# Another order of the first panels of a two-layer network's kernel, with 24 unread products at its end

## What was changed

In layer 1 the FoX value panels are now panels 0 and 1 and the latent ones 2 and 3; the first comes in four quarters of 128 rows, the second in two halves. SP, not ScalarE, loads the positions and the vectors (norm gains, convolution, biases), after panel 5. The last half of x is split before the second panel and no longer between its halves. The sums, the square root and the scaling of the latents' norm move behind panel 3, and their transposes behind the first feature panel. The first products wait for the high part of x and only the third for the low one. Behind the last product TensorE makes 24 more that nothing reads. Layer 2 keeps its order.

```diff
+        def chunk_at(l, chunk):
+            return (A_AT, FV_AT)[chunk] if l > 0 else (FV_AT, A_AT)[chunk]
...
+        def first_panel(k):
+
+            return view(panel_raw(0, 0), 4, 512)[:, k:k + 1, :], weight_rows(w_in, 0, P * k, P, C_FV, 512)
...
+            for k in range(4):
+                dst, src = first_panel(k)
+                sp.dma_start(dst, src).then_inc(s_quarter_in[k] if k < 3 else loaded[slot_of(0, 0, NLO)], 16)
             load_x(1, 0)
             load_x(0, 1)
             load_x(1, 1)
...
+            first_half, second_half = halves(0, 1)
+            sp.dma_start(*first_half).then_inc(s_third_in, 16)
+            sp.dma_start(*second_half).then_inc(loaded[slot_of(0, 1, NLO)], 16)
...
+                    if (l, p) == (0, NLO - 1):
+                        sp.wait_ge(s_setup, 1)
+                        sp.dma_start(pos_row[:], positions.partition_broadcast(P)).then_inc(s_in, 16)
+                        sp.dma_start(pos_col[:], positions.rearrange("a (t p) -> p (a t)", p=P),
+                                     allow_slow_non_contiguous=True).then_inc(s_in, 16)
+                        for dst, src in vector_loads(0):
+                            sp.dma_start(dst, src).then_inc(s_vecs, 16)
...
-            def first_token_panel():
+            def first_value_panel():
...
                 for t in range(NT):
-                    pe.wait_ge(s_x_lo_ready, t + 1)
                     for k in range(4):
-                        if t == 0 and k == 2:
+                        if t == 0 and k == 3:
                             turn_x(0, 0, 1, (0,))
...
+                        tok, dst = slice(P * t, P * t + P), ps[:, B_TOK[1][t], :]
+                        if k == 0:
+                            pe.wait_ge(s_x_hi_ready, t + 1)
+                        pe.matmul(dst, xt_hi[:, k, tok], whi[:, k, :], start=k == 0, stop=False)
+                        pe.matmul(dst, xt_hi[:, k, tok], wlo[:, k, :], start=False, stop=False)
+                        if k == 0:
+                            pe.wait_ge(s_x_lo_ready, t + 1)
+                        ins = pe.matmul(dst, xt_lo[:, k, tok], whi[:, k, :], start=False, stop=False)
...
+            def products_behind_last():
+
+                halves_of = w_hi[:, 0, :].bitcast(BF16)
+                left, left_half = xt_hi[:, 0, 0:P], xt_hi[:, 0, :].bitcast(BF16)[:, 0:P]
+                unread = ps[:, B_UP[0], :]
+                for _ in range(4):
+                    pe.matmul(unread, left, w_hi[:, 0, 0:512], start=True, stop=True)
+                for _ in range(4):
+                    pe.matmul(unread, left_half, halves_of[:, 0:512], start=True, stop=True)
+                for _ in range(4):
+                    pe.matmul(unread, left, w_hi[:, 0, 0:1024:2], start=True, stop=True)
+                for _ in range(4):
+                    pe.matmul(unread, left, w_hi[:, 0, 0:1].broadcast_to([P, 512]), start=True, stop=True)
+                for _ in range(4):
+                    pe.matmul(unread[:, 0:T], left_half, halves_of[:, 0:T], start=True, stop=True)
+                for _ in range(4):
+                    pe.matmul(unread[0:HD, 0:T], left[:, 0:HD], w_hi[:, 0, 0:T], start=True, stop=True)
...
-                    first_token_panel()
-                    second_token_panel()
-                    token_panel(l, 1, 0)
-                    token_panel(l, 1, 1)
+                    first_value_panel()
+                    second_value_panel()
+                    token_panel(l, 0, 0)
+                    token_panel(l, 0, 1)
                     turn_vectors(l)
...
-                latents(l)
+                if l > 0:
+                    latents(l)
                 feature_panel(l, FQ_AT)
+                if l == 0:
+                    latents(l)
                 feature_panel(l, FQ_AT + 1)
...
                     x_hi(l, 0, 1, (0,))
                     x_hi(l, 0, 0, (1,))
+                    x_hi(l, 0, 1, (1,))
                     for half, cols in enumerate(PANEL_HALVES):
...
                         if half == 0:
                             ins.then_inc(s_third_hi, 1)
-                            x_hi(l, 0, 1, (1,))
...
-                    act.dma_start(pos_row[:], positions.partition_broadcast(P)).then_inc(s_in, 16)
...
                     split_hi(l, 2)
-                    load_vectors(l)
...
-                    if p == 2:
+                    if p == (2 if l > 0 else 3):
                         act.wait_ge(s_latent_squares, at("latent_squares", l, 1))
...
                     x_lo(l, 0, 0, 1)
+                    x_lo(l, 0, 1, 1)
                     for half, cols in enumerate(PANEL_HALVES):
...
                         if half == 0:
                             ins.then_inc(s_third_lo, 1)
-                            x_lo(l, 0, 1, 1)
...
-                    if p == 1:
+                    if p == (1 if l > 0 else 3):
                         rms_sums(l)
-                    if p == 2:
+                    if p == 2 and l > 0:
                         rms_scale(l)
...
                     if p == FV_AT + 1:
                         forget_logits(l)
+                        if l == 0:
+                            rms_scale(l)
```

More of the change, by code:

```diff
@@ L231, in build_program @@
         s_in = ctx.enter_context(nc.semaphore("inputs_loaded"))
-        s_first_in = ctx.enter_context(nc.semaphore("first_quarter_loaded"))
-        s_second_in = ctx.enter_context(nc.semaphore("second_quarter_loaded"))
+        s_quarter_in = [ctx.enter_context(nc.semaphore(f"first_panel_quarter_loaded{n}")) for n in range(3)]
         s_third_in = ctx.enter_context(nc.semaphore("second_panel_half_loaded"))
@@ L261, in is_early, with is_latent, chunk_rank @@
             return l > 0 and p in EARLY
+        def chunk_at(l, chunk):
+            return (A_AT, FV_AT)[chunk] if l > 0 else (FV_AT, A_AT)[chunk]
+        def is_latent(l, p):
+            return chunk_at(l, 0) <= p <= chunk_at(l, 0) + 1
+        def chunk_rank(l, chunk):
+            return chunk_at(l, chunk) // 2 + 1
         def turn_of(l, p):
@@ L427, in build_program @@
         N_CONST = 3
-        PANEL_HALVES = (slice(0, 2 * ZW), slice(2 * ZW, 4 * ZW))
-        FIRST_PARTS = [slice(ZW * i, ZW * i + ZW) for i in range(4)]
+        PANEL_HALVES = (slice(0, 1024), slice(1024, 2048))
+        FIRST_PARTS = [slice(512 * i, 512 * i + 512) for i in range(4)]
         N_VECS = 7
@@ L436, in panel_raw @@
                 return early_raw[:, p - A_AT, :]
-            return raw[:, slot_of(l, p, NLO), FIRST_SHIFT if p in EARLY else 0:]
+            return raw[:, slot_of(l, p, NLO), FIRST_SHIFT if is_latent(l, p) else 0:]
         def panel_lo(l, p):
@@ L442, in panel_lo @@
                 return early_lo[:, p - A_AT, :]
-            return w_lo[:, slot_of(l, p, NLO), FIRST_SHIFT if p in EARLY else 0:]
+            return w_lo[:, slot_of(l, p, NLO), FIRST_SHIFT if is_latent(l, p) else 0:]
         def panel_hi(l, p):
@@ L448, in panel_hi @@
                 return early_hi[:, p - A_AT, :]
-            return w_hi[:, slot_of(l, p, NHI), FIRST_SHIFT if p in EARLY else 0:]
+            return w_hi[:, slot_of(l, p, NHI), FIRST_SHIFT if is_latent(l, p) else 0:]
         def turned(i):
@@ L522, in loads @@
         def loads(l, p):
-            if (l, p) == (0, A_AT + 1):
+            if (l, p) in ((0, 0), (0, 1)):
                 return 1
-            if p in (A_AT, A_AT + 1):
-                return len(TOK_COLS) + (1 if (l, p) != (0, 0) else 0)
+            if is_latent(l, p):
+                return len(TOK_COLS) + 1
             return {KEYS_AT: 3, UQ_AT: 4}.get(p, 2)
@@ L550, in cut @@
                         (view(s, k, ncol, a), weight_rows(w, l, r0 + a * P, (k - a) * P, c0, ncol))]
-            if p in (A_AT, A_AT + 1):
-                r0, panel = 512 * (p - A_AT), view(s, 4, ZW)
+            if is_latent(l, p):
+                r0, panel = 512 * (p - chunk_at(l, 0)), view(s, 4, ZW)
                 (c, n), *rest = TOK_COLS
@@ L561, in halves @@
                 return pieces
-            if p in (FV_AT, FV_AT + 1):
-                return cut(w_in, 512 * (p - FV_AT), 4, C_FV, 512)
+            if chunk_at(l, 1) <= p <= chunk_at(l, 1) + 1:
+                return cut(w_in, 512 * (p - chunk_at(l, 1)), 4, C_FV, 512)
             if p == KEYS_AT:
@@ L610, in up_halves, with panel_extents @@
                     for i in range(2)]
-        def panel_extents(p):
-            if p in (A_AT, A_AT + 1):
+        def panel_extents(l, p):
+            if is_latent(l, p):
                 return [(P, slice(0, 4 * ZW))]
@@ L624, in panel_extents, with vector_loads @@
             return [(P, slice(0, PANEL))]
+        def vector_loads(l):
+            one = bass.ds(l, 1)
+            return [(vecs[V_CW:V_CB, :], conv_w[one].rearrange("a j (f n) -> (a j f) n", n=P)),
+                    (vecs[V_CB:V_BG, :], conv_b[one].rearrange("a (f n) -> (a f) n", n=P)),
```

(49 more changed lines are left out.)

## What the kernel has to compute

```python
def _mixer(x, positions, w_in, ...):
    z = x @ w_in
    (c_q, c_kv, k_rope, f_q, f_k, f_v, f_logit, s_q, s_k, s_v, i_q, i_k, i_w, gate_logit) = _split_cols(z)
    q = (_rmsnorm(c_q, q_norm) @ w_uq)...           # latents: 192 and 128 columns
    kv = (_rmsnorm(c_kv, kv_norm) @ w_ukv)...
    log_f = jax.nn.log_sigmoid((f_logit + b_forget).astype(jnp.float32))
    # o_mla, o_fox (values f_v, 512 columns, decay from log_f), o_dsa
    ...
    return merged @ w_out
...
    for l in range(DEPTH):                          # DEPTH 2, SEQ 256, D_MODEL 1024
        y = _mixer(x, ...)
        x = _layernorm(DEEPNORM_ALPHA * x + y, ln1_g[l], ln1_b[l])
        y = _conv_glu_ffn(x, w_up[l], conv_w[l], conv_b[l], w_down[l])
        x = _layernorm(DEEPNORM_ALPHA * x + y, ln2_g[l], ln2_b[l])
```

## The kernel as it stood

| what | value |
|---|---|
| time, median of 3 | 838.98 us |
| profiled execution, its span | 838.7 us |
| PE busy | 826.2 us (99%) |
| DVE, ACT, POOL busy | 605.2 (72%), 464.1 (55%), 113.8 us (14%) |
| granted TensorE clock | 9 tenths or more in all 40 slices |
| PE's share of the chain that ended last | 92% |
| PE's waits | 3.3 us for the constants, then 0.7, 0.4, 0.3, 0.2 and 0.2 us |
| first product of panel 0, of panel 1, of panel 2 | 7.55, 14.09, 19.36 us |
| last product starts | 830.91 us |

### One profiled run, no edit

How to read it: one execution, slowest core, us unless ns; L and a number is a source line. 1 busy time by engine, 2 the same in 40 slices (tenths; PEclk the granted TensorE clock), 3 DMA queues, 4 the chain that set the end, 5 groups by cost and what they waited for, 6 DMA issues and landing times.

```text
span 838.7 us, 15687 instructions
## 1 busy us (share of the span) xinstructions
PE 826.2 (99%) x6326; PEld 770.9 (92%) x6326; DVE 605.2 (72%) x1076; ACT 464.1 (55%) x701; POOL 113.8 (14%) x133
## 2 busy tenths in 40 slices
PE   7999999999999999999999999999999999999996
PEld 6899999999899999988889998998998999999885
DVE  5675788987786877765676568888797687777554
ACT  5675866663456655543447576756545475555440
POOL 1503910006300000000000067000180000000000
PEclk9999999999999999999999999999999999999999
DMA  9959643344579766475847694443467767764731
GB/s 307 240 131 280 192 137 117 136 152 151 165 189 240 197 193 184 160 244 175 267 114 190 127 333 118 145 131 122 151 185 198 190 190 195 200 189 151 250 115 50
DMA packets 190265, 150.98 MB, mean 180 GB/s; under 512 B 32653, under 2 KB 164337, under 8 KB 189937
## 3 DMA queue, kind: packets, MB, share of 16 engines
q1 hardware_dynamic: 181120, 143.09, 57.9%
q10 hardware_dynamic: 9072, 6.90, 3.0%
HBM read 148.63 MB, written 1.06 MB: 178 GB/s over the span
## 4 chain that ended last, share of the span: by engine, by line
PE 92%; DMA 2%; DVE 2%; POOLq 1%; SPq 1%; ACT 1%; ACTq 1%; POOL 1%; issue 0%; DVEq 0%
PE ps L672 28%; PE ps L674 27%; PE ps L673 27%; PE ps L955 3%; PE ps L986 2%; PE ps L967 2%; POOLq L1989 1%; DMA decay<-decay_rows 1%; DMA raw<-w_in 1%; PE ps L730 1%; DVE w_lo L1499 1%; ACTq L1203 0%; ACT w_hi L1154 0%; PE ps L1052 0%; POOL rel_first L1986 0%
## 5 line engine op out<-in xcount | busy, mean ns | idle before, releaser
L1499 DVE TENSOR_TENSOR w_lo<-raw,w_hi 128x2048 fp32r<-128x2048 f32 (+2 forms) x140 | 303.2, 2167 | 111.5 <-ACT w_hi L1154 111.4
L672 PE MATMUL ps<-xt_hi,w_hi 128*128 128x256 f32 x1232 | 344.9, 280 | 0.0
L673 PE MATMUL ps<-xt_lo,w_hi 128*128 128x256 f32 x1232 | 340.6, 276 | 0.0
L674 PE MATMUL ps<-xt_hi,w_lo 128*128 128x256 f32 x1232 | 340.5, 276 | 0.0
L1154 ACT ACTIVATE w_hi<-raw 128x2048 fp32r<-128x2048 f32 (+3 forms) x142 | 253.0, 1786 | 77.9 <-PE ps L674 71.0
L672 PEld LDWEIGHTS ps<-xt_hi,w_hi 128*128 128x128 f32 x1232 | 231.3, 188 | 3.3 <-issue 2.0
L673 PEld LDWEIGHTS ps<-xt_lo,w_hi 128*128 128x128 f32 x1232 | 231.7, 188 | 0.0
L674 PEld LDWEIGHTS ps<-xt_hi,w_lo 128*128 128x128 f32 x1232 | 231.3, 188 | 0.0
L672 PE MATMUL ps<-w_hi,ht_hi 128*128 128x512 f32 x176 | 68.6, 390 | 0.0
L674 PE MATMUL ps<-w_hi,ht_lo 128*128 128x512 f32 x176 | 68.5, 389 | 0.0
L673 PE MATMUL ps<-w_lo,ht_hi 128*128 128x512 f32 x176 | 68.5, 389 | 0.0
(11 more groups left out here) (252 smaller groups left out, 1276.1 us busy)
## 6 DMA issues: line engine op xcount, KB each, us to landing
raw<-ffn_w_up SPq DMA_DIRECT2D x88, 512.0 KB, 5.2
raw<-w_in SPq DMA_DIRECT2D x84, 512.0 KB, 5.5
raw<-ffn_w_down SPq DMA_DIRECT2D x32, 512.0 KB, 4.0
raw<-w_branch SPq DMA_DIRECT2D x24, 512.0 KB, 4.4
raw<-w_out SPq DMA_DIRECT2D x16, 512.0 KB, 4.6
raw<-ffn_w_down SPq DMA_DIRECT2D x24, 256.0 KB, 3.0
decay<-decay_rows ACTq DMA_DIRECT2D x2, 1024.0 KB, 8.6
ln_g<-ln_g ACTq DMA_DIRECT2D x4, 512.0 KB, 3.5
```

The lines of the kernel that those rows point to most:

```text
L672: pe.matmul(dst, a_hi, b_hi, start=first, stop=False)
L673: pe.matmul(dst, a_hi, b_lo, start=False, stop=False)
L674: return pe.matmul(dst, a_lo, b_hi, start=False, stop=last)
L1499: ins = dve.tensor_tensor(low, panel_raw(l, p)[0:n, cols], panel_hi(l, p)[0:n, cols].bitcast(F32), ALU.subtract)
```

## Measured

About level: a run takes 0.27% more time than it did.

The changed kernel takes 841.45 us, the median of 7 runs (840.81 to 841.97). The kernel before, in the same 7 rounds, takes 838.98 us (838.8 to 839.54). The ratio is 1.0027, 95% interval 1.0018 to 1.0037: slower by 2.5 us.

The account below looks back on a forecast made before the run. The prediction took TensorE, busy in 99% of the span, as the bound: new idle time at the second panel and first feature copy, +2.0 to +2.6 us less some slack, gave 840.9 us, 8 times in 10 between 838.2 and 842.3.

Parts of the forecast that it names:

- The main cause: Start of layer 1's second panel: its split queues behind the last x half, so it starts at 15.5 to 16.1 us, not 14.1.
- the unread products: 24 TensorE products behind the last read one: 0.23 us each, ending near 836.6 us, ahead of the end at 838.7; cost nothing.
- The other way that the prediction allowed: Early layer 1: first quarters land early, transposes come 1 us sooner, ScalarE catches up; about 837.8 us, no separate chance given.
- The small wins: Start of layer 1: three shorter waits of some 0.5, 0.6 and 0.4 us, all used up by the late second panel.
- the earlier first quarter: First panel of layer 1: its first quarter waits for fewer transfers, a gain of some 0.5 us.
- token 1: First products of layer 1: token 1 no longer waits for its low part, a gain of 0.6 us.
- the third panel: Layer 1, third panel: TensorE's wait for it goes, a gain of 0.4 us.
- The loss up to the end of the four panels: Layer 1's first four panels: they end at 30.5 to 31.0 us, where they ended at 30.4 before.
- The second cause: First feature copy: square root, Exp and Ln with table loads stand before it on ScalarE; TensorE waits about 2 us.
- the square root's table load: ScalarE ahead of Exp and Ln: 1.28 us load plus 0.55, moved from 24 us to after VectorE's sums, near 32.7.

## Looking back

### Why the prediction was right, and which term was too large

**The main cause: the second panel waits behind the last half of x.** The change splits the last half of x before the first half of the second panel, on ScalarE and on VectorE. The prediction said that from the end of the x transposes four steps would then follow one another (x_hi, w_hi, w_lo, product), and that TensorE would start the panel at 15.5 to 16.1 us instead of 14.1. It started at 16.08 us, after an idle time of 1.50 us that ended with w_lo. With the x half put back between the halves, and the rest of the new order kept, the panel started at 13.92 us with no wait, and the kernel took 839.71 us instead of 841.61 (both without the unread products). So this one step is worth 1.9 us, and in that form the kernel cannot be told from the one before (839.47 us, ratio 1.0004, 0.9995 to 1.0012). The other way that the prediction allowed, x transposes 1 us sooner, did not come: the last ones started at 12.59 us, and at 12.52 before.

**The small wins ahead of it.** The prediction counted 0.5 us for the earlier first quarter, 0.6 us for token 1 and 0.4 us for the third panel, and said that the late second panel eats them. The third panel did start without its wait, which had been 0.27 us. For token 1 TensorE's own idle time had been 0.25 us. The earlier quarter brought nothing that can be told from the spread: w_lo of the first quarter was done at 5.55 us, but TensorE runs its 20 clock-keeping products first and began at 7.06 us, and the old order began at 7.06 to 7.55 us in three profiled executions. All wins together show once both new waits are gone: the kernel then takes 838.81 us against 839.65, 0.8 us less.

**The loss up to the end of the four panels was a little more than forecast.** The vectors' transpose, which follows them, came at 31.07 us, for 30.5 to 31.0 forecast (the 14.95 us for its 72 products add up to 14.93). The prediction set this against 30.4 in its one trace of the kernel before, a loss of 0.1 to 0.6 us. That execution was a late one: in two more profiled executions with the old order the transpose came at 30.03 and 30.14 us, and in the new order without the unread products at 31.36. So up to there the change costs 0.6 to 1.3 us.

**The second cause was right, its size was not.** Because the latent panels come third, the square root of their norm lands on ScalarE directly before Exp and Ln, and all of this stands before the copy that frees the first feature bank. The prediction gave the resulting wait 2 us, from 37.4, when TensorE would want the bank, to 39.4, when the copy would end. It was 0.75 us, from 38.09 to 38.84. Two terms were off, by about 0.7 us each.

On ScalarE's side the prediction let the square root's table load begin when VectorE's sums were ready. It does not wait for them. The load ran from 32.10 to 33.38 us while the last sums were still being made (VectorE's last accumulator read ended at 33.27), so its 1.28 us cost next to nothing. With the x half put back it ended at 31.41 us, and the root itself then waited until 31.82. In the kernel before the load had started at 23.93 us, as the sums ended, only because ScalarE had been busy with a panel until 23.91; two neighbouring times were taken for a dependence. So the roots were done at 33.87 us and not at 34.6, although the sums came 0.6 us later than forecast, and the copy ended at 38.70. On TensorE's side the prediction went straight from the four panels to the feature panel. It left out the vectors' transpose and the 0.37 us wait for its copy, 0.64 us together (31.07 to 31.71), which stood in the kernel before too.

What the new order puts into ScalarE's row is the wait for the sums and the two roots: between the copy of the token panel and the load for Exp there are 1.8 us now (32.08 to 33.89) and were 0.03 before (31.54 to 31.57). The load for Exp was there before as well.

That a load and its table's first use stand 1.29 us apart (32.10 and 33.39) is what the trace shows. The Trainium skill, "ScalarE: Activation LUTs", section "What ACT_TABLE_LOAD costs", gives 1.283 us for the load, with which the trace agrees, and a drain of 1.38 us on top at each switch, with which it does not: no such gap stands between load and first use here, nor ahead of the load (Exp ends at 35.41 us, the next load starts at 35.45).

**The two waits are not a sum.** With the 1.50 us wait gone, the second grew from 0.75 to 1.14 us, so by the waits alone 1.1 us should be won, and 1.9 were; the rest is not traced to a step. With the roots of layer 1 left out as well, which also spares Exp its table load and so shortens ScalarE's row by 1.27 us, the second wait went and 1.1 us more were won.

**The unread products.** The prediction said that they cost nothing, since they end ahead of the last store. At first the times spoke against it: the profiled spans had grown by 1.0 us and the time by 2.5, and TensorE's own end had moved from 831.3 to 837.7 us. Two kernels that separate them settled it. The kernel before with the 24 products added took 839.46 us beside 839.47, and the changed kernel without them 841.61 us. Most of the missing 1.5 us lay in the one profiled execution of the kernel before, whose span of 838.7 us is 1.0 above the median of 33 others: over all executions the median span is 837.7 us before and 839.5 us now.

**What the sum missed, and what was luck.** The prediction had 2.0 to 2.6 us inside the span and nothing outside. There were some 1.8 inside and some 0.2 outside. The term outside comes with the issuer of the positions and vectors: the median of time minus span is 1.93 to 2.09 us with SP as issuer in all four kernels measured that way, and 1.74 us in the one that differs from such a kernel by having ScalarE issue them. Which step behind the span takes it is not shown by any run here; the Trainium skill, "Runtime: NRT & Kernel Launch", section "The ~15µs preamble/postamble breakdown", lists a barrier over all engines and a reset of the DMA rings there. The total, 841.45 us, lay inside the range and 0.5 us above the 840.9 us forecast. The mechanism of both losses was right, but that the sum came so close was in part luck: the second wait was too large by 1.25 us, and the loss up to the end of the four panels and the term outside the span were too small.

### What to carry to other kernels

When two jobs on an engine feed the same consumer, put the one whose input is already there first: here ScalarE idled 1.33 us for the x half ahead of the panel half, and then the panel was late. Price a reordering by the longest chain of dependent steps behind the last arrival, not by busy time, and ask of each step whether it really waits for its data (the square root's table load did not). Leaving one function out of a row can also spare its neighbour a table load, so read which load went before crediting the gain. Before explaining a difference of under 1.5 us by two profiled spans, compare the spans of many executions: one pair here showed 1.0 us where the medians differ by 1.8.

### What the runs showed of the hardware that was not expected

- Four fp32r products of 512 columns that read every second column took 1.80 us, 0.45 us each. With adjacent columns four took 0.92 us, with one column broadcast 0.88 us, and in bfloat16 0.88 us.
- Products behind the last one keep the granted clock at 1.00 to the end (without them it averaged 0.83 of full speed from 830 to 838.7 us), and the kernel gets no faster by it (839.46 beside 839.47 us).
- The issuing engine of nine small loads changes the time outside the profiled span by 0.2 to 0.3 us in the medians. With ScalarE as issuer in the new order the times spread over 6.5 us, against 1.8 us for the kernel before. Why is open.
- The table loads run ahead of the wait of the instruction that needs them: the square root's ended at 31.41 us and the root started at 31.82, when VectorE's sums were there. Exp and then Ln took a load each (33.89 and 35.45 us), and with the square root left out Exp took none.
- The first products differ in pace between executions: in the new order three of them took 0.78 us in one profiled execution and 1.39 us in another, with a granted clock of 1.00 in both. Why is open.
